# Inverse square roots moved from GpSimd to VectorE, and two instructions of the expert loop moved

## The chip, the cores and the metric

The kernel runs on one core of a Trainium2 chip (trn2). The metric is the device time of one execution in microseconds (us). The core's engines are TensorE (PE), VectorE (DVE), ScalarE (ACT), GpSimd (POOL) and SyncE (SP, which here only issues the transfers of the large weights). They run independently and are ordered by semaphores.

## What is computed

Two blocks over a sequence of 256 tokens of width 1024, in float32. The first block has two layers, each with three layer norms and a mixture of 16 experts; the second has one layer with four root-mean-square norms (the last on the output) and a mixture of its own:

```python
for l in range(DEPTH):                       # DEPTH = 2
    q, k, v, r, a_low, u, v_sgu = split_proj(x @ w_in[l])
    y_gla = gla_group(...)                   # o * rsqrt(mean(o*o) + RMS_EPS), gain, silu(r)
    y_sgu = sgu_group(...)                   # layer norm of v per group, spatial mixing
    h = concatenate([y_gla, y_sgu]) @ w_out[l]
    x = layer_norm(DN_ALPHA * x + h, ln_g[l, 0], ln_b[l, 0])
    x = layer_norm(DN_ALPHA * x + mem_xattn(x, mem, ...), ln_g[l, 1], ln_b[l, 1])
    x = layer_norm(DN_ALPHA * x + grouped_moe(x, ...), ln_g[l, 2], ln_b[l, 2])
...
# mixture: every token has two of 16 experts (FF = 512)
    h = silu(xt @ w_gate[e]) * (xt @ w_up[e])
    y = y + gate[:, e:e + 1] * (h @ w_down[e])
...
# second block: attention and a state-space mixer
    u = u * rsqrt(mean(u * u) + EPS)         # per group, state-space norm
    x = x + (gate_a * y_a + gate_b * y_b) @ w_out
    x = x + hier_moe(rms_norm(x, ffn_norm_g), ...)
    x = x + sigmoid(x @ w_ple_gate) * (p @ w_ple_proj)
return rms_norm(x, final_norm_g)
```

## The kernel before

**Split weights.** Matmuls keep float32 accuracy with high and low parts. Every weight passes in units of 128x1024 elements: SyncE loads two units with one transfer, ScalarE copies a unit to its high part (`split`, line 1217), VectorE subtracts to get its low part (`split`, line 1523), and TensorE uses both. Six units (`SPLIT`) can be in flight: ScalarE may write unit n when unit n-6 is used. Each engine executes in the order in which its function issues. A call such as `split(4)` therefore stands in both engines' order by hand.

**Roots.** There are fourteen inverse square roots: in each of two layers one for the norm of v, one for the norm of the attention output and three for layer norms, and four in the second block. VectorE adds epsilon and raises `var_ready` (`root_inverted`, line 1546), GpSimd waits for it and raises to the power -0.5 in place (`root`, line 566), and VectorE waits for `rstd_ready` (`root_ready`, line 1552). In `layer_norm` (line 1556) this wait stands behind the first multiply, in the norm of v behind eight multiplies (line 1828). GpSimd's other work in that part is to issue transfers of gains and biases (`load_norm`), each behind the norm that used the ones before (`normed`).

**Links.** `link` (line 34) gives an instruction a semaphore and makes the engine wait for it before the next one: the next instruction reads what this one wrote.

**The mixture.** Each token picks two experts, and at most 64 rows per expert are gathered (`experts_own`). For expert e, the orders are as follows.
- TensorE: `gate_up(e, 0)`, `add(e-2)` (output of an earlier expert added to the sums, lines 852 to 863), `gather` for an expert four to seven ahead (only while e < 12), `gate_up(e, 1)` (line 824), then three of four `down(e-1, k)` (line 850), `slots_turned(e)` (line 841), the fourth `down`, and `hidden_turned` (line 833). `slots_turned` waits for ScalarE's copy of gate and up (`gu_copied`), because it writes into the same bank.
- ScalarE: `silu(e-1)`, two splits, `hidden(e-1)` (line 1285, waits for VectorE's `product`), two splits, `packed` (line 1275, only while e < 12), four splits, the copy of gate and up (line 1289), two splits, the copy of the turned slots into `spread` (`places_turned`, line 1293), two splits, `output(e-1)` (line 1298).
- VectorE: selection masks for four experts (`choose`, line 1737, in experts 0, 4 and 8), `product(e-1)` (line 1743), two splits, `hidden(e-1)` (line 1747), two splits, eight splits, `output(e-1)` (line 1752) and `slot_gates(e)` (line 1759), which waits for `spread` (`spread_copied`). ScalarE's `output(e)` waits for it (`gates_copied`).

Splits of iteration e on both engines are the last two units of up(e), the four of down(e-1), the four of gate(e+1) and the first two of up(e+1).

**Names in the timelines.** A tile `stats` holds all the small statistics. `L1567` and `L1580` are the additions of epsilon in the two norms, `L1571` and `L1573` the two multiplies of a layer norm, `L1584` the product of a root-mean-square norm, `L1852` the state update of the linear attention, which `L1011` on TensorE reads, and `L1877` the product behind the attention output's root.

Of the kernel before, what the change touches and what calls it, by code (L numbers as in the profile page):

```python
# [46 lines left out]
def build(nc, a, out):  # L47
# [186 lines left out]
    with ExitStack() as ctx:  # L234
# [16 lines left out]
        with ExitStack() as dense_only:  # L251
# [23 lines left out]
        exponent = sb("exponent", [P, 8])  # L275
# [14 lines left out]
            arg_ready arg_exp var_ready rstd_ready stored picks_ready routed tok_high tok_low residual_ready""".split()  # L290
# [148 lines left out]
        def minus_half(*shape):  # L439
            n = 1  # L440
            for k in shape:
                n *= k
            dims = " ".join("abc"[:len(shape)])
            return exponent[:, 0:n].rearrange(f"p ({dims}) -> p {dims}", **dict(zip("abc", shape)))

# [74 lines left out]
        def _(pool):  # L520
# [17 lines left out]
            chain.link(nc.gpsimd.memset(exponent[:], -0.5))  # L538
# [25 lines left out]
            roots = 0  # L564

            def root(v):

                nonlocal roots
                roots += 1
                pool.wait_ge(S["var_ready"], roots)  # L570
                nc.gpsimd.tensor_tensor(v, v, minus_half(*v.shape[1:]), ALU.pow).then_inc(S["rstd_ready"], 1)

# [18 lines left out]
            for l in range(DEPTH):  # L591
                if l:
                    pool.wait_ge(S["normed"], TT * 3 * l)
                    load_layer(l)
                root(v_rstd)
                root(o_rs)
                for k in range(3):
                    root(rstd)
                    load_norm(3 * l + k + 1)
            root(rstd)  # L600
            load_norm(3 * DEPTH + 1)
            root(u_rs)
            load_norm(3 * DEPTH + 2)
            pool.wait_ge(S["m2_ready"], TT)
            pool.dma_start(p_tok, a["p_2"][0, 0].rearrange("(t p) n -> p t n", p=P)).then_inc(S["p_loaded"], 16)
            root(rstd)
            load_norm(3 * DEPTH + 3)
            root(rstd)
# [3 lines left out]
        def _(pe):  # L612
# [186 lines left out]
            def experts_own(m):  # L799
# [75 lines left out]
                for e in range(NE + 2):  # L875
                    if 0 < e < NE:
                        pe.wait_ge(gu_copied[m], e)
                        pe.wait_ge(spread_copied[m], e)
                    if e < NE:
                        gate_up(e, 0)  # L880
                    if e >= 2:
                        add(e - 2)
                    if e < NE - QUAD:
                        pe.wait_ge(picks_made[m], e // QUAD + 2)
                        pe.wait_ge(x_packed[m], GROUPS + e)
                        gather(e // QUAD + 1, e % QUAD, YS)
# [622 lines left out]
        def _(dve):  # L1509
# [5 lines left out]
            roots = 0  # L1515
# [30 lines left out]
            def root_inverted(ins):  # L1546

                nonlocal roots
                roots += 1
                ins.then_inc(S["var_ready"], 1)  # L1550

            def root_ready():

                dve.wait_ge(S["rstd_ready"], roots)

            def layer_norm(k, src, splits=0, arrived=None):
# [10 lines left out]
                root_inverted(V.tensor_scalar(rstd, mean_var[:, :, 1:2], LN_EPS, None, ALU.add))  # L1567
                split(splits)
                dve.wait_ge(S["norm_loaded"], norm_need[k])
                for t in range(TT):  # L1570
                    link(V.scalar_tensor_tensor(src[:, t, :], src[:, t, :], mean_var[:, t, 0:1], norm_p[:, 0, :], ALU.subtract, ALU.mult))  # L1571
                    root_ready()
                    V.scalar_tensor_tensor(x[:, t, :], src[:, t, :], rstd[:, t, :], norm_p[:, 1, :], ALU.mult, ALU.add).then_inc(S["normed"], 1)  # L1573

            def rms_norm(k, src, dst, scratch):

                for t in range(TT):
                    i = V.scalar_tensor_tensor(scratch[:, t, :], src[:, t, :], 1.0 / D, src[:, t, :], ALU.mult, ALU.mult, accum_out=rstd[:, t, :])
                link(i)
                root_inverted(V.tensor_scalar(rstd, rstd, RMS_EPS, None, ALU.add))  # L1580
                root_ready()
# [147 lines left out]
            def experts_own(m):  # L1729
# [38 lines left out]
                for e in range(NE + 1):  # L1768
# [9 lines left out]
                    if e < NE:  # L1778
                        split(8)
                    if e:  # L1780
                        output(e - 1)
                    if e < NE:
                        slot_gates(e)
                split(4)

            for l in range(DEPTH):
# [36 lines left out]
                root_inverted(V.tensor_scalar(v_rstd, v_mv[:, :, :, 1:2], LN_EPS, None, ALU.add))  # L1823
# [6 lines left out]
                root_ready()  # L1830
# [40 lines left out]
                root_inverted(V.tensor_scalar(o_rs, o_ms, 1.0 / DV, RMS_EPS, ALU.mult, ALU.add))  # L1871
                root_ready()
# [177 lines left out]
            root_inverted(V.tensor_scalar(u_rs, u_ms, float(SGR) / D, RMS_EPS, ALU.mult, ALU.add))  # L2050
            root_ready()
# [58 lines left out]
```

## Time and profile before

| | us |
|---|---|
| median of three runs | 1741.81 |
| lowest and highest | 1739.1, 1753.14 |
| the profiled execution | 1741.81 |
| its span | 1739.8 |
| TensorE busy | 1532.9 |
| VectorE busy | 1282.3 |
| ScalarE busy | 1119.2 |
| GpSimd busy | 53.3 |

The span runs from the first to the last instruction of the profiled execution; what a run takes beyond it lies around the program. Busy time of an engine is the sum over its instructions, which overlap a little at their ends, so the distance from one start to the next is the safer measure inside a chain. A timeline gives for each instruction its start, its duration, the engine, the source line, the operation, the tile written and those read, and in brackets the engine's idle time ahead of it with what ended that. Neighbouring instructions of one line are merged, with their number behind an x.

### The profile page before, as it was taken

To read this page: it belongs to the slowest core of one execution; us is meant where nothing else is said; L and a number is where in the kernel's file an instruction comes from. 1 tells how busy PE (TensorE), PEld (TensorE's weight loads), DVE (VectorE), ACT (ScalarE), POOL (GpSimd) and SP (SyncE) were. 2 spreads that over 40 slices of the span, in tenths; PEclk is the share of its full clock that TensorE was granted. 3 is DMA by queue.
4 is the path that set the end of the run, shared out by engine and by line. 5 is a ranking of instruction groups with operands and counts; after the bars stand their busy time and mean duration, and the time that the engine had idled before them with its cause. 6 is when DMAs were issued, how large, how long until landed. Compare 5 with 4: busy or idle time off the path is not lost.

```text
span 1739.8 us, 20807 instructions
## 1 busy us (share of the span) xinstructions
PE 1532.9 (88%) x7971; PEld 1286.4 (74%) x7971; DVE 1282.3 (74%) x1616; ACT 1119.2 (64%) x1335; POOL 53.3 (3%) x82
## 2 busy tenths in 40 slices
PE   7999868999995999976999996788997679999975
PEld 5788746888884788965788884776886568888854
DVE  4756466999995476445999998457655569999963
ACT  4544427999993544424999996257553349999952
POOL 4000000000001000000000000000000000000000
PEclk9999979999997999998999998889998889999988
DMA  9445245999995445433999997234433439999940
GB/s 325 145 170 194 97 169 186 393 390 394 395 395 194 145 146 193 146 121 111 375 391 393 393 394 290 95 124 133 141 116 131 140 132 383 390 391 395 394 188 24
DMA packets 176693, 422.76 MB, mean 243 GB/s; under 512 B 7052, under 2 KB 7216, under 8 KB 176576
## 3 DMA queue, kind: packets, MB, share of 16 engines
q1 hardware_dynamic: 172400, 407.92, 64.3%
q0 software_dynamic: 4176, 13.30, 2.3%
q8 instruction: 70, 1.15, 0.3%
q14 instruction: 47, 0.39, 0.1%
HBM read 420.15 MB, written 1.05 MB: 242 GB/s over the span
## 4 chain that ended last, share of the span: by engine, by line
PE 56%; issue 23%; DVE 14%; ACT 4%; DMA 1%; POOL 1%; DVEq 0%; SPq 0%; POOLq 0%; ACTq 0%
PE ps L626 11%; PE ps L627 10%; PE ps L628 10%; PE ps L824 9%; DVE w_low L1523 8%; PE ps L850 4%; PE ps L861 2%; ACT w_high L1217 2%; PE ps L833 2%; PE ps L811 2%; DMA raw<-in_w_in 1%; PE ps L707 1%; DVE out_low L1752 1%; PE ps L1050 1%; PE ps L1032 1%
## 5 line engine op out<-in xcount | busy, mean ns | idle before, releaser
L1523 DVE TENSOR_TENSOR w_low<-raw,w_high 128x1024 fp32r<-128x1024 f32 x588 | 695.2, 1223 | 292.9 <-ACT w_high L1217 290.7
L1217 ACT ACTIVATE w_high<-raw 128x1024 fp32r<-128x1024 f32 x588 | 599.7, 1056 | 342.0 <-PE ps L628 333.7
L626 PE MATMUL ps<-w_high,act_high 128*128 128x512 f32 x464 | 188.9, 407 | 26.5 <-issue 10.7
L627 PE MATMUL ps<-w_low,act_high 128*128 128x512 f32 x464 | 185.6, 400 | 0.0
L628 PE MATMUL ps<-w_high,act_low 128*128 128x512 f32 x464 | 185.2, 399 | 0.0
L850 PE MATMUL ps<-w_high,hT 128*128 128x512 f32 x384 | 154.6, 403 | 0.5
L850 PE MATMUL ps<-w_low,hT 128*128 128x512 f32 x384 | 153.7, 400 | 0.0
L824 PE MATMUL ps<-w_high,x_odd 128*128 128x512 f32 x384 | 152.3, 397 | 0.0
L824 PE MATMUL ps<-w_low,x_odd 128*128 128x512 f32 x384 | 150.2, 391 | 0.0
L626 PEld LDWEIGHTS ps<-w_high,act_high 128*128 128x128 f32 x464 | 90.4, 195 | 51.2 <-issue 29.2
L1523 DVE TENSOR_TENSOR w_low<-work,w_high 128x1024 fp32r<-128x1024 f32 x96 | 113.2, 1223 | 0.0
L1523 DVE TENSOR_TENSOR w_low<-x_res,w_high 128x1024 fp32r<-128x1024 f32 x90 | 106.1, 1223 | 0.0
L628 PEld LDWEIGHTS ps<-w_high,act_low 128*128 128x128 f32 x464 | 90.1, 194 | 19.8
L627 PEld LDWEIGHTS ps<-w_low,act_high 128*128 128x128 f32 x464 | 90.6, 195 | 18.5
L1217 ACT ACTIVATE w_high<-work 128x1024 fp32r<-128x1024 f32 x96 | 95.8, 1046 | 0.7 <-DMA work<-in_w_down 0.3
L833 PEld LDWEIGHTS ps<-work 128*128 128x128 f32 x768 | 93.0, 192 | 3.7
L626 PE MATMUL ps<-act_high,w_high 128*128 128x256 f32 x288 | 84.7, 294 | 7.1 <-ACT work L1241 4.6
L833 PE MATMUL ps<-work 128*128 128x64 f32 x768 | 90.9, 271 | 0.0
L1217 ACT ACTIVATE w_high<-x_res 128x1024 fp32r<-128x1024 f32 x90 | 89.8, 1045 | 0.0
L850 PEld LDWEIGHTS ps<-w_high,hT 128*128 128x128 f32 x384 | 73.7, 192 | 19.1 <-DVE w_low L1523 2.0
L850 PEld LDWEIGHTS ps<-w_low,hT 128*128 128x128 f32 x384 | 73.6, 192 | 15.2
L627 PE MATMUL ps<-act_low,w_high 128*128 128x256 f32 x288 | 83.8, 291 | 0.0
(350 smaller groups left out, 2833.0 us busy)
## 6 DMA issues: line engine op xcount, KB each, us to landing
raw<-in_w_up SPq DMA_DIRECT2D x96, 1024.0 KB, 8.6
raw<-in_w_gate SPq DMA_DIRECT2D x51, 1024.0 KB, 8.9
raw<-in_w_down SPq DMA_DIRECT2D x48, 1024.0 KB, 8.5
work<-in_w_gate SPq DMA_DIRECT2D x45, 1024.0 KB, 8.5
x_res<-in_w_down SPq DMA_DIRECT2D x45, 1024.0 KB, 8.2
raw<-in_w_in SPq DMA_DIRECT2D x44, 1024.0 KB, 6.1
raw<-in_w_out SPq DMA_DIRECT2D x12, 1024.0 KB, 4.9
raw<-in_wk_x SPq DMA_DIRECT2D x8, 1024.0 KB, 5.1
```

The costliest lines, as they stand in the source:

```text
L626: pe.matmul(out, lh, rh, start=first, stop=False)
L627: pe.matmul(out, lh, rl, start=False, stop=False)
L628: return pe.matmul(out, ll, rh, start=False, stop=last)
L707: i = pe.transpose(dst[:, c, :], src[:, t, c * P:c * P + P], ident[:])
L811: i = pe.matmul(dst[:, part, c * QUAD * OWN:(c + 1) * QUAD * OWN], x_tok[part][:, t, c0:c0 + P], picked[q % 2][:, t, :, 0, :], start=(t == ...
L824: i = pe.matmul(HS[:, part, :], own_rows(e, 2 * j + c), weights(u, 512 * c, 512 * c + 512)[half_w], start=(j + c + half_w == 0), stop=(j + ...
L833: i = pe.matmul(HS[:, 1, at_f:at_f + OWN], gu_own[:, part * FF + f * P:part * FF + f * P + P], twice, start=True, stop=True)
L850: i = pe.matmul(YS[:, b, :], hT[:, k, :], weights(u, 512 * b, 512 * b + 512)[half_w], start=(k + half_w == 0), stop=(k + half_w == FC))
L861: i = pe.matmul(SUMS[t][:, b, :], spread[:, e % 2, (P + 2 * NE) * t:(P + 2 * NE) * t + P], y[:, 512 * b:512 * b + 512], start=False, stop= ...
L1032: i = pe.matmul(slot_ps(L + f"s{t}")[:, h * T:h * T + T], qT[:, 2 * h + k, t * P:t * P + P], kT[:, 2 * h + k, :], start=(k == 0), stop=(k ...
L1217: A(split_unit(n)[0], raw_unit(n), ACT.Copy).then_inc(high_ready, 1)
L1523: V.tensor_tensor(split_unit(n)[1], raw_unit(n), split_unit(n)[0].bitcast(F32), ALU.subtract).then_inc(low_ready, 1)
```

## The change

Three things change. The inverse roots are computed on VectorE by `rsqrt`: an integer shift and an integer multiply-add give a first value, and three steps of Newton's method refine it. Each of its twelve operations is linked, and so is the addition of epsilon ahead of it. The semaphores and the constant for GpSimd go. In `rms_norm` the factor 1/D moves from the squares into the addition. On TensorE, `slots_turned` now comes after two `down` instead of three. On VectorE, `slot_gates(e)` now stands between the halves of the eight splits instead of behind `output(e-1)`. GpSimd's order keeps its `load_norm` calls, and the last gain's load now comes ahead of the load of p.

```diff
-            def root(v):
-                roots += 1
-                pool.wait_ge(S["var_ready"], roots)
-                nc.gpsimd.tensor_tensor(v, v, minus_half(*v.shape[1:]), ALU.pow).then_inc(S["rstd_ready"], 1)
...
-                root(v_rstd)
-                root(o_rs)
-                for k in range(3):
-                    root(rstd)
-                    load_norm(3 * l + k + 1)
-            root(rstd)
+                load_norm(3 * l + 1)
+                load_norm(3 * l + 2)
+                load_norm(3 * l + 3)
             load_norm(3 * DEPTH + 1)
-            root(u_rs)
             load_norm(3 * DEPTH + 2)
+            load_norm(3 * DEPTH + 3)
             pool.wait_ge(S["m2_ready"], TT)
             pool.dma_start(p_tok, ...)
-            root(rstd)
-            load_norm(3 * DEPTH + 3)
-            root(rstd)
...
-                        for k in range(FC - 1):
+                        for k in range(2):
                             down(e - 1, k)
                     if e < NE:
                         pe.wait_ge(gu_copied[m], e + 1)
                         pe.wait_ge(turner_ready[m], 1)
                         slots_turned(e)
                     if 0 < e <= NE:
-                        down(e - 1, FC - 1)
+                        for k in range(2, FC):
+                            down(e - 1, k)
...
+            def rsqrt(at, count):
+                v = st[:, at:at + count]
+                y, h, q = (st[:, 640 + 8 * k:640 + 8 * k + count] for k in range(3))
+                yi = y.bitcast(mybir.dt.int32)
+                link(V.tensor_scalar(yi, v.bitcast(mybir.dt.int32), 1, None, ALU.logical_shift_right))
+                link(V.tensor_scalar(yi, yi, -1.0, float(0x5F3759DF), ALU.mult, ALU.add))
+                link(V.tensor_scalar(h, v, -0.5, None, ALU.mult))
+                for k in range(3):
+                    link(V.tensor_tensor(q, y, y, ALU.mult))
+                    link(V.tensor_tensor(q, q, h, ALU.mult))
+                    link(V.scalar_tensor_tensor(v if k == 2 else y, q, 1.5, y, ALU.add, ALU.mult))
...
-                root_inverted(V.tensor_scalar(rstd, mean_var[:, :, 1:2], LN_EPS, None, ALU.add))
+                link(V.tensor_scalar(rstd, mean_var[:, :, 1:2], LN_EPS, None, ALU.add))
+                rsqrt(28, TT)
                 split(splits)
                 dve.wait_ge(S["norm_loaded"], norm_need[k])
                 for t in range(TT):
                     link(V.scalar_tensor_tensor(src[:, t, :], src[:, t, :], mean_var[:, t, 0:1], norm_p[:, 0, :], ALU.subtract, ALU.mult))
-                    root_ready()
                     V.scalar_tensor_tensor(x[:, t, :], ...).then_inc(S["normed"], 1)
...
                     if e < NE:
-                        split(8)
+                        split(4)
+                        slot_gates(e)
+                        split(4)
                     if e:
                         output(e - 1)
-                    if e < NE:
-                        slot_gates(e)
```

The norm of v, the attention output's norm, `rms_norm` and the state-space norm change in the same way as `layer_norm`: a linked addition and `rsqrt` for `root_inverted`, and no `root_ready`.

## Rows read from the trace of the kernel before

**Rows 1.** The page: busy time, share of the span and instructions of each engine.

```profile
PE 1532.9 (88%) x7971; PEld 1286.4 (74%) x7971; DVE 1282.3 (74%) x1616; ACT 1119.2 (64%) x1335; POOL 53.3 (3%) x82
```

**Rows 2.** Table by stretches: length; PE, PEld, DVE, ACT, POOL busy; clock; DMA; GB/s.

```profile
427.62:443.53 15.91, 15.91 (x85) 13.52 (x84) 15.91 (x17) 15.39 (x20) 0.00 (x0) 1.00 1.04 393
...
495.95:511.49 15.54, 15.28 (x75) 12.39 (x74) 15.54 (x17) 14.27 (x17) 0.00 (x0) 1.00 1.05 395
```

**Rows 3.** Timeline, VectorE in a layer norm ahead of a mixture.

```profile
236.04 0.17 DVE L1567 TENSOR_SCALAR stats<-stats 128x2 f32<-128x2 f32 x1
236.12 1.28 DVE L1571 SCALAR_TENSOR_TENSOR gate_a<-gate_a,stats,norm_params 128x1024 f32<-128x1024 f32 x1
...
238.08 1.28 DVE L1573 SCALAR_TENSOR_TENSOR x_res<-gate_a,stats,norm_params 128x1024 f32<-128x1024 f32 x1 [0.69 <-POOL stats L571]
```

**Rows 4.** Timeline, VectorE in the router: four linked small operations.

```profile
257.15 0.56 DVE L1611 TENSOR_TENSOR stats<-stats 128x2 f32<-128x2 f32 x3
257.75 0.17 DVE L1612 TENSOR_TENSOR stats<-stats 128x8 f32<-128x8 f32 x1
```

**Rows 5.** Timeline, VectorE in two root-mean-square norms.

```profile
1094.23 2.48 DVE L1584 SCALAR_TENSOR_TENSOR work<-x_res,stats,norm_params 128x1024 f32<-128x1024 f32 x2 [1.56 <-DMA norm_params<-in_mix_norm_g]
...
1382.47 0.17 DVE L1580 TENSOR_SCALAR stats<-stats 128x2 f32<-128x2 f32 x1
...
1383.47 2.48 DVE L1584 SCALAR_TENSOR_TENSOR work<-x_res,stats,norm_params 128x1024 f32<-128x1024 f32 x2 [0.83 <-POOL stats L571]
```

**Rows 6.** Timeline, linear attention: its states, their readers in both layers, its norm.

```profile
74.33 2.20 DVE L1852 SCALAR_TENSOR_TENSOR gate_a<-gate_a,stats,ps 64x128 f32<-64x128 f32 x6
...
76.73 1.10 PE L1011 MATMUL ps<-gate_a,gate_b 64*64 64x128 f32 x32
...
86.65 2.16 DVE L1877 SCALAR_TENSOR_TENSOR work<-ps,stats,xbc 128x128 f32<-128x128 f32 x8 [1.76 <-POOL stats L571]
...
617.22 1.10 PE L1011 MATMUL ps<-gate_a,gate_b 64*64 64x128 f32 x32 [1.21 <-issue]
```

**Rows 7.** Timeline, VectorE in the first mixture.

```profile
283.63 4.63 DVE L1523 TENSOR_TENSOR w_low<-raw,w_high 128x1024 fp32r<-128x1024 f32 x4 [1.02 <-ACT w_high L1217]
...
288.46 0.42 DVE L1743 TENSOR_TENSOR work<-work,ps 128x256 f32<-128x256 f32 x1
...
400.45 1.42 DVE L1737 TENSOR_TENSOR picked_odd<-slot_no,stats 128x256 fp32r<-128x256 f32 x4
...
442.69 4.63 DVE L1523 TENSOR_TENSOR w_low<-raw,w_high 128x1024 fp32r<-128x1024 f32 x4
...
448.43 0.15 DVE L1759 TENSOR_REDUCE stats<-spread 128x1 f32<-128x2 f32 x1
448.49 0.41 DVE L1743 TENSOR_TENSOR work<-work,ps 128x256 f32<-128x256 f32 x1
...
464.44 0.41 DVE L1743 TENSOR_TENSOR work<-work,ps 128x256 f32<-128x256 f32 x1
```

**Rows 8.** Timeline, ScalarE in the first mixture.

```profile
284.44 0.40 ACT L1293 ACTIVATE spread<-ps 128x288 fp32r<-128x288 f32 x1
...
290.23 0.41 ACT L1285 ACTIVATE hT<-work 128x256 fp32r<-128x256 f32 x1
...
299.93 0.41 ACT L1293 ACTIVATE spread<-ps 128x288 fp32r<-128x288 f32 x1
...
440.71 1.00 ACT L1289 ACTIVATE work<-ps 128x1024 f32<-128x1024 f32 x1
441.61 2.00 ACT L1217 ACTIVATE w_high<-raw 128x1024 fp32r<-128x1024 f32 x2
443.51 0.39 ACT L1293 ACTIVATE spread<-ps 128x288 fp32r<-128x288 f32 x1
...
448.94 0.42 ACT L1285 ACTIVATE hT<-work 128x256 fp32r<-128x256 f32 x1
```

**Rows 9.** The chain that ended last: start, length, line, in the first mixture.

```profile
423.62 2.81 PE ps L850 x12
```

More of the change, by code:

```diff
@@ L274, in build @@
         slot_no = sb("slot_no", [P, OWN])
-        exponent = sb("exponent", [P, 8])
         csT = W2[0:SH, HB * 384:HB * 384 + T]
@@ L289, in build @@
             conv_done xbc_ready dt_soft dt_ready e_ready m_ready u_ready usq_ready m2_ready
-            arg_ready arg_exp var_ready rstd_ready stored picks_ready routed tok_high tok_low residual_ready""".split()
+            arg_ready arg_exp stored picks_ready routed tok_high tok_low residual_ready""".split()
         S = {n: sem(n) for n in names}
@@ L437, in stat @@
             return flat.rearrange(f"p ({dims}) -> p {dims}", **dict(zip("abcd", shape)))
[L439 to L444, printed above, removed]
         bn, mean_var, rstd = stat(0, TT, 2, 6), stat(24, TT, 2), stat(28, TT, 1)
@@ L537, in _ @@
             chain.link(nc.gpsimd.iota(slot_no[:], [[1, OWN]], base=0, channel_multiplier=0, allow_small_or_imprecise_dtypes=True))
-            chain.link(nc.gpsimd.memset(exponent[:], -0.5))
             nc.gpsimd.memset(st[:], 0.0).then_inc(S["consts_ready"], 1)
@@ L562, in load_mix_params @@
                     pool.dma_start(dst, bcast(vec[l], 512)).then_inc(S["mixp_loaded"], 16)
-            roots = 0
-            def root(v):
-                nonlocal roots
-                roots += 1
-                pool.wait_ge(S["var_ready"], roots)
-                nc.gpsimd.tensor_tensor(v, v, minus_half(*v.shape[1:]), ALU.pow).then_inc(S["rstd_ready"], 1)
             def load_norm(k):
@@ L1514, in _ @@
             turned = 0
-            roots = 0
             def split(count):
@@ L1544, in tiles_low @@
                                           high[:, :, at].bitcast(F32), ALU.subtract), name)
[L1546 to L1554, printed above, removed]
+            def rsqrt(at, count):
[9 more added lines that the diff above has]
+                    link(V.scalar_tensor_tensor(v if k == 2 else y, q, 1.5, y, ALU.add, ALU.mult))
             def layer_norm(k, src, splits=0, arrived=None):
@@ L1577, in rms_norm @@
                 for t in range(TT):
-                    i = V.scalar_tensor_tensor(scratch[:, t, :], src[:, t, :], 1.0 / D, src[:, t, :], ALU.mult, ALU.mult, accum_out=rstd[:, t, :])
+                    i = V.scalar_tensor_tensor(scratch[:, t, :], src[:, t, :], 1.0, src[:, t, :], ALU.mult, ALU.mult, accum_out=rstd[:, t, :])
                 link(i)
-                root_inverted(V.tensor_scalar(rstd, rstd, RMS_EPS, None, ALU.add))
-                root_ready()
+                link(V.tensor_scalar(rstd, rstd, 1.0 / D, RMS_EPS, ALU.mult, ALU.add))
+                rsqrt(28, TT)
                 dve.wait_ge(S["norm_loaded"], norm_need[k])
@@ L1822, in _ @@
                 link(i)
-                root_inverted(V.tensor_scalar(v_rstd, v_mv[:, :, :, 1:2], LN_EPS, None, ALU.add))
+                link(V.tensor_scalar(v_rstd, v_mv[:, :, :, 1:2], LN_EPS, None, ALU.add))
+                rsqrt(128, TT * SG)
                 dve.wait_ge(S["mixp_loaded"], 64 * (l + 1))
@@ L1829, in _ @@
                 link(i)
-                root_ready()
                 for t in range(TT):
@@ L1870, in _ @@
                     link(V.tensor_reduce(o_ms[:, t, :], osq[:, t].rearrange("p b (a n) -> p b a n", a=PAIRS), AX, ALU.add))
-                root_inverted(V.tensor_scalar(o_rs, o_ms, 1.0 / DV, RMS_EPS, ALU.mult, ALU.add))
-                root_ready()
+                link(V.tensor_scalar(o_rs, o_ms, 1.0 / DV, RMS_EPS, ALU.mult, ALU.add))
+                rsqrt(48, TT * GH)
                 for t in range(TT):
@@ L2049, in _ @@
             dve.wait_ge(S["usq_ready"], 1)
-            root_inverted(V.tensor_scalar(u_rs, u_ms, float(SGR) / D, RMS_EPS, ALU.mult, ALU.add))
-            root_ready()
+            link(V.tensor_scalar(u_rs, u_ms, float(SGR) / D, RMS_EPS, ALU.mult, ALU.add))
+            rsqrt(624, TT * SGR)
             dve.wait_ge(S["norm_loaded"], norm_need[3 * DEPTH + 1])
```

## The prediction

> **What bounds the kernel now.** The page comes first: over the span TensorE is the busiest engine, VectorE and ScalarE follow, and GpSimd is nearly empty [rows 1]. Those shares are means over two kinds of stage, so the table by stretches comes next. In an expert that still gathers tokens for a later one, TensorE is busy for all of its 15.91 us and VectorE too, with ScalarE at 15.39; in one of the last four, which gather nothing, VectorE is busy for 15.54 of 15.54 us and TensorE for 15.28 [rows 2]. In the experts three engines therefore run with no slack, and what decides is which wait closes a round. There are 48 such experts (16 in each of three mixtures). Outside them the matmuls wait for VectorE only at the norms. The timelines of these places give the remaining rows, in the order of the sum below.
>
> **Part 1: fourteen inverse roots move from GpSimd to VectorE.** Removed is, for each, the hand-over to GpSimd, one `pow` there and the hand-over back. Added are twelve small VectorE operations (three to start, nine for three refinement steps), each of which waits for the one before, and a wait behind the addition of epsilon, so thirteen spacings. The trace has the same kind of chain in the router: three linked operations on 128x2 elements and the start of the next lie 257.15 to 257.75, so 0.20 us each [rows 4]. The integer operations (a shift, and an int32 multiply-add) are in no row; I take them at the same price. Their lower bound is the one unlinked neighbour in the rows, 0.08 us from the addition to the next instruction [rows 3]. So a root costs 13 x 0.20 = 2.6 us on VectorE; its bounds are 13 x 0.08 = 1.0 and, if an integer operation took double, 3.0.
>
> This bound is also where a rule of the Trainium skill stands against the sum. The page "VectorE: DVE Perf Modes", section "The DRAIN you can't avoid", says that a chain of VectorE operations with a semaphore after each takes as long as one with a single semaphore at the end. If the links are free in that sense, the chain runs at the unlinked pace and all of part 1 shrinks as in the third rival below. Here the rows speak for 0.20 against 0.08, so the sum goes by 0.20.
>
> What of it lies on the path:
> - *Layer norms in front of a mixture and at the start of a layer (4).* The addition starts at 236.04, the first multiply at 236.12 beside the `pow`, and the second multiply, which makes x, at 238.08 [rows 3], that is 2.04 us after the addition. Afterwards it is 2.60 + 1.31 (the first multiply and its link) = 3.9. TensorE waits for x. 4 x 1.9 = 7.5 us.
> - *Root-mean-square norms (4).* From the addition to the product 1.00 us now (1382.47 to 1383.47), and 2.6 afterwards. This is the one ahead of the second block's router; I price the state-space norm and the last one, which are chained in the same way, alike: 3 x 1.6 = 4.8. At the first one the product waited 1.56 us for a transfer of the gain, until 1094.23 [rows 5]. Its addition thus began 1.56 + 0.17 earlier, at 1092.5; afterwards 1092.5 + 2.6 = 1095.1, so 0.9. The factor 1/D that moves from the squares into the addition adds no instruction.
> - *The norm of v in each of two layers.* Today the `pow` hides behind eight multiplies. Afterwards VectorE is 2.6 - 0.08 = 2.5 us later from there on, and what is late next is the state of the linear attention: its last updates start at 74.33 and take 2.20, to 76.53, and TensorE reads the states at 76.73, a slack of 0.2. In the second layer TensorE already sat idle 1.21 us ahead of the same matmuls [rows 6]. So 2.3 + 2.5 = 4.8. Other TensorE work does not cover it: the matmuls are issued in order.
> - *The norm of the attention output (2).* VectorE idled 1.76 us for the `pow` [rows 6], of some 1.9 between addition and product; 2.6 in its place is 0.7 more. Between nothing (if the transposes that read the result come later anyway) and 0.7 each I take 0.3: 2 x 0.3 = 0.6.
> - *Layer norm behind the mixer output (2).* TensorE has column work of another projection there, and six split units ahead. I price it at nothing; without that cover it would be 2 x 2.5 = 5.
>
> Part 1 is 7.5 + 4.8 + 0.9 + 4.8 + 0.6 = 18.6 us. The dropped `pow` frees GpSimd, which nobody was waiting for otherwise: its norm loads wait for `normed` as before, so they start no earlier. The load of p moves behind the last gain's load, some 280 us ahead of its reader: nothing.
>
> **Part 2: `slot_gates` moves into the middle of eight splits.** It costs 0.06 us itself, from 448.43 to the product at 448.49 [rows 7]. What matters is its wait, for ScalarE's copy into `spread`. In a middle expert VectorE reaches the new place at 442.69, where the last four splits start [rows 7], and the copy starts at 443.51 and takes 0.39 [rows 8]. So it waits 1.2 us. Behind it in VectorE's queue stand four splits, `output` and the product of gate and up. For that product ScalarE waits (`hidden`), and after `hidden` ScalarE has eight splits, the pack, the copy of gate and up and then again the copy into `spread`. This is a closed round through two engines that did not exist before, and shifting an engine can't absorb it. Its length:
> - ScalarE from `hidden` to the end of the `spread` copy, in a stretch without idle time: 290.23 to 299.93 + 0.41 = 10.11 [rows 8];
> - hand-over 0.04 (a product from 448.49 that takes 0.41 [rows 7], and `hidden` at 448.94 [rows 8]), `slot_gates` 0.06, then four splits and `output`, 442.69 to 448.43 = 5.74, the product 0.41 [rows 7], hand-over 0.04.
>
> Together 16.40 us against 15.91 now. In two of eleven intervals VectorE also builds four selection masks between `output` and product, 1.42 [rows 7]. Before, the eleven intervals from the first product (288.46) to the twelfth (464.44) [rows 7] took 175.98 us; now 11 x 16.40 + 2 x 1.42 = 183.2, so 7.3 more. The last four intervals have no pack, a copy as wide as that of gate and up and so about 0.95 less on ScalarE: 15.45, under VectorE's own 15.54, so no change. At the start the first `slot_gates` must wait for a copy that ends at 284.84 [rows 8], where four splits began at 283.63 [rows 7]: 284.9 + 4.6 = 289.5 for the first product instead of 288.46, 1.0 more. That is 8.3 a mixture, and 3 x 8.3 = 25 us. The bounds: nothing, if VectorE finds the copy done, and 16.6 a round (some ScalarE stretches show hand-overs of 0.2 more), which is 3 x 10.5 = 32.
>
> **Part 3: `slots_turned` goes ahead of the third `down` instead of the fourth.** Nothing is added. It waits for ScalarE's copy of gate and up, which now has eight `down` matmuls of cover (2.81 / 12 x 8 = 1.87 us [rows 9]) instead of twelve. That copy (1.00 us [rows 8]) stands behind a split which needs the last `up` unit used (0.95 a split, from two between 441.61 and 443.51 [rows 8]). It ends no sooner than 0.95 + 1.0 and some 0.25 of matmul tail and hand-overs, 2.2, after the last `up` matmul. TensorE stalls 0.3 to 0.7 an expert, and its round is 15.91 + 0.35 = 16.26. That is under 16.40, so it is hidden in part 2's round; alone it would cost 33 x 0.35 = 12. What it gives, an earlier `spread`, is not used: ScalarE still has two splits between its two copies.
>
> **Sum.** 18.6 + 25 = 43.6 us on a span of 1739.8. The profiled execution took 1741.81 in all, 2.0 around its span, and is itself the median of the three runs shown. 1741.8 + 43.6 = 1785.4; I say 1786.
>
> **Rivals.**
> 1. *The wait at `slot_gates` is absorbed.* VectorE, once 1.2 us late, stays so and finds the copy done. For it: in the last four experts it would. Against it: the closed round of 16.40, while VectorE waited on ScalarE there for nothing before. Time: 1741.8 + 18.6 = 1760.
> 2. *TensorE's clock gives way.* The stalls of part 3 break an unbroken stream. If the granted clock fell to 0.95 in the 33 gathering experts, each would take some 0.75 more. Against it: the clock is 1.00 in both stretches of [rows 2], and in the second TensorE is idle for 0.26. Time: 1786 + 25 = 1811.
> 3. *Not slower.* The small chain runs at the unlinked 0.08 us and the reordered mixture has no closed round. Part 1 is then 4 x 0.3 + 0.8 + 1.0 = 3.0, and the mixture can fall no lower than VectorE's own work, 11 x 15.54 + 2 x 1.42 = 173.8 instead of 176.0, so -7 in all. Time: 1738 to 1745. It decides if a linked operation follows its neighbour in under 0.1 us. Against it stand [rows 4]. No row leaves room for 1% faster.
> 4. *Only the mixtures slow down,* the chain being cheap: 1741.8 + 3 + 25 = 1770.
>
> **How the numbers follow.** Forecast 0.66, rival 1 0.12, rival 2 0.08, rival 3 0.10, rival 4 0.04. The range goes from 1762, just inside rival 1, to 1802 (both upper bounds of parts 1 and 2: 1786 + 7 + 5 and some clock loss). About 1% is what a measurement of this kernel can tell from no change, so over 1759 counts as slower: the forecast, rivals 2 and 4 and more than half of rival 1, 0.85. Same is rival 3 and the rest, 0.13. Faster keeps 0.02.
>
> **What the new profile would show.** Part 1: thirteen starts of 0.20 us behind each epsilon, no GpSimd operation there, and x 1.9 us later. Part 2: VectorE idle ahead of `slot_gates` for 0.5 to 1.3 us in experts 1 to 11, ending with the copy into `spread`, ScalarE idle some 1.2 ahead of `hidden`, and rounds of 16.4, with 17.8 where masks are built and 15.5 in the last four. Part 3: TensorE idle 0.3 to 0.7 ahead of `slots_turned`. The prediction is wrong if the rounds stay at 15.9, or if the int32 operations show another duration than their neighbours.

## Result and profile after

| | before | after |
|---|---|---|
| time, median of 4 runs | 1746.43 us (1739.1 to 1753.14) | 1800.58 us (1796.67 to 1802.6) |
| profiled execution: span | 1739.8 us | 1796.8 us |
| mean granted TensorE clock | 0.943 | 0.939 |

The kernel is slower: ratio 1.0308 (95% interval 1.0255 to 1.0362), which is 54 us; between the two profiled spans it is 57.0 us.

First the page of the kernel after (busy time, and the granted clock in 40 slices). It answers to [rows 1].

```profile
PE 1549.1 (86%) x7971; PEld 1290.1 (72%) x7971; DVE 1311.1 (73%) x1784; ACT 1120.5 (62%) x1335; POOL 32.7 (2%) x67
PEclk9999979999996999987999998889997899999988
```

The busy times tell little of a loss of 57 us. The waits of the kernel after name the places (engine, line, what it waited for: us in total, times, longest).

```profile
ACT hT L1262 <- DVE work L1722: 66.0, 44, 3.1
PEld ps L817 <- ACT work L1266: 54.6, 48, 2.6
PE ps L817 <- ACT work L1266: 33.8, 48, 2.2
DVE stats L1738 <- ACT spread L1270: 38.2, 38, 2.3
```

Three engines wait for each other inside the experts: ScalarE for the product of gate and up, `slots_turned` (L817) for ScalarE's copy, and `slot_gates` (L1738) for the copy into `spread`.

**VectorE's timeline after**, at a layer norm, at the first expert of a mixture and in a middle one (start, duration, engine, line, operation, then idle time and what ended it):

```profile
239.58 0.17 DVE L1546 TENSOR_SCALAR stats<-stats 128x2 f32<-128x2 f32 x1
239.78 0.17 DVE L1527 TENSOR_SCALAR stats<-stats 128x2 int32<-128x2 int32 x1
239.99 0.17 DVE L1528 TENSOR_SCALAR stats<-stats 128x2 int32<-128x2 int32 x1
...
241.96 0.16 DVE L1533 SCALAR_TENSOR_TENSOR stats<-stats 128x2 f32<-128x2 f32 x1
242.16 1.29 DVE L1551 SCALAR_TENSOR_TENSOR gate_a<-gate_a,stats,norm_params 128x1024 f32<-128x1024 f32 x1
243.48 1.28 DVE L1552 SCALAR_TENSOR_TENSOR x_res<-gate_a,stats,norm_params 128x1024 f32<-128x1024 f32 x1
...
289.21 0.15 DVE L1738 TENSOR_REDUCE stats<-spread 128x1 f32<-128x2 f32 x1 [2.27 <-ACT spread L1270]
...
361.36 0.41 DVE L1722 TENSOR_TENSOR work<-work,ps 128x256 f32<-128x256 f32 x1
...
372.13 0.16 DVE L1738 TENSOR_REDUCE stats<-spread 128x1 f32<-128x2 f32 x1 [0.94 <-ACT spread L1270]
372.20 4.62 DVE L1499 TENSOR_TENSOR w_low<-raw,w_high 128x1024 fp32r<-128x1024 f32 x4
376.74 1.28 DVE L1731 SCALAR_TENSOR_TENSOR out_low<-ps,stats,out_high 128x1024 fp32r<-128x1024 f32 x1
377.93 0.41 DVE L1722 TENSOR_TENSOR work<-work,ps 128x256 f32<-128x256 f32 x1
```

The norm answers to [rows 3]: from the addition (239.58) to the first multiply (242.16) 2.58 us, to the one that makes x (243.48) 3.90. The integer operations start 0.20 to 0.21 us apart like their f32 neighbours, as the links of [rows 4] do. In the expert, VectorE now idles 0.94 us ahead of `slot_gates`, and the round from product to product is 377.93 - 361.36 = 16.57 us. The 15.91 of [rows 2] is a round of TensorE, which before was 15.9 to 16.1 in every gathering expert behind the first two; from product to product this interval took 15.54 before (353.36 to 368.90), because VectorE, late from its masks, was catching up. The sum of the eleven intervals, in the table below, is the fair comparison.

**ScalarE's timeline after**, the same round:

```profile
361.80 0.42 ACT L1262 ACTIVATE hT<-work 128x256 fp32r<-128x256 f32 x1 [1.20 <-DVE work L1722]
...
364.10 1.03 ACT L1252 ACTIVATE act_high<-ps 128x1024 fp32r<-128x1024 f32 x1
...
368.90 1.00 ACT L1266 ACTIVATE work<-ps 128x1024 f32<-128x1024 f32 x1
...
371.70 0.40 ACT L1270 ACTIVATE spread<-ps 128x288 fp32r<-128x288 f32 x1
...
378.38 0.42 ACT L1262 ACTIVATE hT<-work 128x256 fp32r<-128x256 f32 x1 [1.20 <-DVE work L1722]
```

**TensorE's timeline after**: the states of the linear attention (L988), then the same round (L787 gathers, L826 is `down`, L817 `slots_turned`, L809 `hidden_turned`), then a place at the start of the third mixture:

```profile
78.74 1.56 PE L988 MATMUL ps<-gate_a,gate_b 64*64 64x128 f32 x28 [2.37 <-issue]
...
363.65 0.40 PE L787 MATMUL ps<-picked_even,aux_low 128*128 128x256 f32 x2
...
369.19 0.39 PE L826 MATMUL ps<-w_low,hT 128*128 128x512 f32 x1
369.95 0.53 PE L817 MATMUL ps<-turner,picked_odd 128*128 128x288 f32 x2 [0.37 <-ACT work L1266]
370.33 0.39 PE L826 MATMUL ps<-w_high,hT 128*128 128x512 f32 x1
...
1483.87 0.53 PE L817 MATMUL ps<-turner,picked_even 128*128 128x288 f32 x2 [2.16 <-ACT work L1266]
...
1486.78 3.51 PE L809 MATMUL ps<-work 128*128 128x64 f32 x16
```

The copy of gate and up ends at 368.90 + 1.00 = 369.90 and `slots_turned` starts at 369.95. Between two `down` matmuls without it lie 0.23 us, so it could have started at 369.42: 0.53 us lost, and about 0.1 more until the next `down`, 0.38 behind it instead of 0.27 (e6 below). In the two rounds of each mixture that follow VectorE's masks TensorE idles 1.5 us there, and in the first round 2.16.

The pack (364.10) starts as the last gathering matmul ends (363.65 + 0.40). The split behind it starts 0.99 us later, as in e3 below, where the pack waited for TensorE (357.79 to 358.78), and not 0.90 as in the round before, where it did not (347.62 to 348.52). So TensorE holds ScalarE back there by a little. From `hidden` to the end of the copy into `spread` ScalarE takes 371.70 + 0.40 - 361.80 = 10.30 us, where the forecast had 10.11.

**The chain of waits after**, up to the product at 361.36 with which that round starts, goes through ScalarE and VectorE and not through TensorE, and does so in the following rounds too:

```profile
355.12 0.41 ACT spread L1270
355.53 0.02 issue
355.55 0.15 DVE stats L1738
355.70 4.54 DVE w_low L1499 x4
360.24 1.20 DVE out_low L1731
361.44 0.34 DVE work L1722
```

**Stretches after** (us, busy time of PE, PEld, DVE, ACT and POOL with the number of instructions, granted clock, DMA share, GB/s): the middle round, and the 13.8 us from 2.84 us behind the first product, in the first and in the third mixture.

```profile
361.36:377.93 16.57, 16.20 (x84) 13.47 (x83) 15.63 (x17) 15.38 (x18) 0.00 (x0) 1.00 1.01 370
...
296.66:310.46 13.80, 11.64 (x59) 9.15 (x58) 12.76 (x13) 13.09 (x16) 0.00 (x0) 1.00 1.02 371
...
1478.00:1491.80 13.80, 11.64 (x45) 9.34 (x44) 12.75 (x13) 11.40 (x14) 0.00 (x0) 0.76 1.01 373
```

In the middle round every engine has slack (16.20 of 16.57 is the most), which is the mark of a loop of waits. At the start of the third mixture the granted clock was 0.76 on the mean, so the lower of its two levels (1.2 and 2.4 GHz) for about half of the 13.8 us, behind TensorE's stall of 2.16 us; the sixteen small matmuls of L809 took 3.51 us there and 1.89 elsewhere. The first and second mixture have the same stall of 2.16 us (at 302.53 and 862.29) and kept a clock of 1.00. The kernel before stalls 1.29 us in this place and has a clock of 1.00 (1434 to 1448).

The mixtures are best compared by the time from the first product to the twelfth (the eleven intervals that gather) and from there to the sixteenth. All are differences of starts in VectorE's timelines; the kernels below are the experiments.

| us | first to twelfth, mixtures 1, 2, 3 | twelfth to sixteenth |
|---|---|---|
| before | 175.98, 175.97, 175.94 | 62.18, 62.17, 62.16 |
| after | 184.65, 184.67, 188.39 | 62.36, 62.98, 62.40 |
| e2: part 2 alone | 183.35, 183.35, 183.35 | 62.18, 62.16, 62.16 |
| e3: part 3 alone | 181.96, 181.97, 182.56 | 62.36, 62.36, 62.35 |
| e4: parts 2 and 3 | 186.17, 184.58, 185.21 | 62.36, 62.36, 62.35 |
| e5: `slot_gates` one split later | 176.28, 176.28, 176.23 | 62.19, 62.18, 62.19 |
| e6: part 3, copy earlier | 176.52, 176.51, 176.52 | 62.18, 62.18, 62.18 |
| e7: before, copy earlier | 175.32, 175.29, 175.30 | 62.38, 63.52, 62.18 |
| e9: after, both waits opened | 176.50, 176.49, 176.47 | 62.19, 62.18, 62.19 |
| e10: parts 1 and 2 | 183.34, 183.35, 183.32 | 62.19, 62.19, 62.19 |
| e11: parts 1 and 3 | 181.95, 183.55, 184.13 | 62.37, 62.37, 62.38 |

So of the 57.0 us, 8.67 + 8.70 + 12.45 = 29.8 lie in the gathering experts, where the forecast had 21.9, and 27.2 everywhere else, where it had 18.6 + 3.

### The profile page after: what moved, and what is told of

Its sections match the earlier page's. It is cut to its first block, busy times and chain, and to the rows that moved or that the text cites. A ratio compares the mean times of both kernels' runs of the same rounds, so it can differ in the third digit from the quotient of the medians.

```text
span 1796.8 us, 20954 instructions
## 1 busy us (share of the span) xinstructions
PE 1549.1 (86%) x7971; PEld 1290.1 (72%) x7971; DVE 1311.1 (73%) x1784; ACT 1120.5 (62%) x1335; POOL 32.7 (2%) x67
## 4 chain that ended last, share of the span: by engine, by line
PE 41%; DVE 31%; ACT 20%; issue 6%; DMA 1%; DVEq 0%; ACTq 0%
DVE w_low L1499 18%; ACT w_high L1194 14%; PE ps L602 11%; PE ps L603 10%; PE ps L604 10%; DVE out_low L1731 3%; ACT work L1266 1%; PE ps L800 1%; PE ps L683 1%; PE ps L826 1%; PE ps L787 1%; ACT x_odd L1252 1%; PE ps L1027 1%; ACT spread L1270 1%; PE ps L1009 1%
## 5 line engine op out<-in xcount | busy, mean ns | idle before, releaser
L826 PE MATMUL ps<-w_high,hT 128*128 128x512 f32 x384 | 156.0, 406 | 0.1
L826 PE MATMUL ps<-w_low,hT 128*128 128x512 f32 x384 | 155.2, 404 | 0.0
L809 PEld LDWEIGHTS ps<-work 128*128 128x128 f32 x768 | 94.7, 194 | 4.1
L809 PE MATMUL ps<-work 128*128 128x64 f32 x768 | 92.5, 274 | 0.0
L826 PEld LDWEIGHTS ps<-w_high,hT 128*128 128x128 f32 x384 | 74.2, 193 | 18.2 <-DVE hT L1726 0.9
L826 PEld LDWEIGHTS ps<-w_low,hT 128*128 128x128 f32 x384 | 74.2, 193 | 15.8
L604 PE MATMUL ps<-act_high,w_low 128*128 128x256 f32 x288 | 84.4, 293 | 0.0
```

The lines of the kernel that those rows point to most:

```text
L604: return pe.matmul(out, ll, rh, start=False, stop=last)
L809: i = pe.matmul(HS[:, 1, at_f:at_f + OWN], gu_own[:, part * FF + f * P:part * FF + f * P + P], twice, start=True, stop=True)
L826: i = pe.matmul(YS[:, b, :], hT[:, k, :], weights(u, 512 * b, 512 * b + 512)[half_w], start=(k + half_w == 0), stop=(k + half_w == FC))
```

## Experiments

No kernel leaves out work of the computation. The median of before on the chip of e1 to e4 was 1751.27 us, on that of e5 to e8 1748.27, on that of e9 to e11 1750.47.

**The three parts, each alone.** e1 has the new roots in the old order of the mixture. e2 and e3 leave the roots alone; their edits against the kernel before are

```diff
 e2 (VectorE)
-                        split(8)
+                        split(4)
+                        slot_gates(e)
+                        split(4)
                     if e:
                         output(e - 1)
-                    if e < NE:
-                        slot_gates(e)
 e3 (TensorE)
-                        for k in range(FC - 1):
+                        for k in range(2):
                             down(e - 1, k)
...
                         slots_turned(e)
                     if 0 < e <= NE:
-                        down(e - 1, FC - 1)
+                        for k in range(2, FC):
+                            down(e - 1, k)
```

> Part 1 alone: the fourteen roots on VectorE, the expert loop as before. The forecast's theory says plus 18.6 us (7.5 in the four layer norms around the mixtures, 5.7 in the root-mean-square norms, 5.4 in the linear attention), so about 1765 against 1746, with expert rounds of 15.9. The rival that the small chain is cheap says plus 3. From the trace of the changed kernel a third reading is possible: the places outside the mixtures add up to some 26, not 18.6 (57.0 less 8.7, 8.7 and 12.4 inside the three, and what their starts take), because TensorE's matmuls run at the lower clock for longer behind longer waits; that reading says plus 23 to 28.

Measured: 1768.23 us, 1.0105 (1.0072 to 1.0138), so +18.4 us by the ratio, with 13 to 24 in its interval. Each mixture's rounds are as before: its sixteen products are all late by one amount, 4.1 us in the first, 13.1 in the second, 25.1 in the third. From the addition of epsilon at v to that at the attention output each layer lost 2.55 us. The profiled spans differ by 23.0 us; 5.6 of these lie in one stretch (the last section) in which kernels with the old roots scatter as much. So the cost is there, it lies outside the mixtures, and its size agrees with 18.6. The interval does not exclude the third reading, some 23 us, but it excludes the 3 us of a cheap chain.

> Part 2 alone: slot_gates between the halves of the eight splits, all else as before. The theory of the closed round says rounds of 16.4 to 16.6 us in experts 1 to 11 (17.8 where masks are built), 15.6 in the last four, and plus 8.3 to 9.7 a mixture, 25 to 29 in all. The rival that the wait is absorbed says rounds of 15.9 and a change of under 3 us. The 3.9 us lost once in the third mixture of the changed kernel should be missing here if it came from TensorE's early stall in part 3.

Measured: 1772.21 us, 1.0121 (1.0088 to 1.0154), +21 us. VectorE's timeline of e2:

```profile
353.81 0.41 DVE L1743 TENSOR_TENSOR work<-work,ps 128x256 f32<-128x256 f32 x1
...
364.40 0.16 DVE L1759 TENSOR_REDUCE stats<-spread 128x1 f32<-128x2 f32 x1 [0.76 <-ACT spread L1293]
...
370.20 0.41 DVE L1743 TENSOR_TENSOR work<-work,ps 128x256 f32<-128x256 f32 x1
```

The round is 16.39 us. The wait is not absorbed; it recurs in every round, and the eleven intervals grow by 7.4 us in every mixture. This excludes the first rival.

> Part 3 alone: slots_turned ahead of the third down, all else as before. The forecast worked out a TensorE round of 15.91 + 0.35 = 16.26, hence plus 12 us if part 3 stands alone. A rival: ScalarE has idle time (0.5 us a round) and comes earlier relative to TensorE, so that the stall vanishes: plus 0 to 2. The opposite rival: ScalarE's copy keeps its place behind four splits, TensorE stalls 0.6 to 0.8 us each time, plus 20 to 25.

Measured: 1766.23 us, 1.0090 (1.0057 to 1.0124), +15.8 us, between the theories (the interval goes from 10 to 22). The eleven intervals of the three mixtures grew by 18.6 us together. TensorE's timeline of e3, then ScalarE's, then the chain of waits:

```profile
362.88 0.39 PE L850 MATMUL ps<-w_low,hT 128*128 128x512 f32 x1
363.65 0.53 PE L841 MATMUL ps<-turner,picked_odd 128*128 128x288 f32 x2 [0.37 <-ACT work L1290]
364.01 0.40 PE L850 MATMUL ps<-w_high,hT 128*128 128x512 f32 x1
```

```profile
357.79 1.03 ACT L1276 ACTIVATE act_high<-ps 128x1024 fp32r<-128x1024 f32 x1 [0.85 <-PE ps L811]
...
362.59 1.00 ACT L1290 ACTIVATE work<-ps 128x1024 f32<-128x1024 f32 x1
```

```profile
357.79 0.95 ACT act_high L1276
...
363.65 0.53 PE ps L841 x2
...
373.34 0.95 PE ps L811 x8
...
374.32 0.94 ACT act_low L1276
```

This is a second closed round, which the prediction did not have. TensorE stalls for ScalarE's copy; so its next gathering is late; the pack (`act_high`) waits 0.85 us for the gathering; the four splits and the copy behind the pack are then late too, and the copy is what TensorE waits for. Pack to end of copy is 363.59 - 357.79 = 5.80; the rest, in the chain, is TensorE's work from `slots_turned` (363.65) to the end of the gathering, which the next pack follows at 374.32. So the round is 374.32 - 357.79 = 16.53 us. From product to product it shows as 16.53, 17.91, 15.54 and 16.22, again because VectorE catches up behind its masks; the mean loss in the first two mixtures is 5.98 / 11 = 0.54 us a round.

> Parts 2 and 3 together, roots as before. If the round through VectorE and ScalarE is the longest and covers TensorE's stall, this costs what part 2 costs alone (25 to 29 us), plus at most a few for one lost stretch at the lower clock; then part 3 adds nothing on top. If the two stalls add, it is the sum of e2 and e3. With e1 it must give the whole change: about 54.

Measured: 1781.21 us, 1.0178 (1.0144 to 1.0212), +31 us. Part 3 is not hidden behind part 2. It adds 1.2 to 2.8 us to the eleven intervals of each mixture, 5.9 in all, of some 9 us (1781.21 - 1772.21); the remaining 3 are not located.

**The place of the wait, and of the copy.** e5 puts `slot_gates` one split later than e2. e6 is e3 with ScalarE's copy of gate and up one split earlier; e7 is the kernel before with that same edit.

```diff
 e5 (VectorE, against e2)
-                        split(4)
+                        split(5)
                         slot_gates(e)
-                        split(4)
+                        split(3)
 e6 against e3, and e7 against before (ScalarE)
-                        split(4)
+                        split(3)
                         gate_up(e)
-                        split(2)
+                        split(3)
                         places_turned(e)
                         split(2)
```

> Part 2 alone, but one split later: slot_gates behind the fifth of the eight splits, not the fourth. In the closed round VectorE then has three splits instead of four behind it, 1.14 us less: 16.40 - 1.14 = 15.26, under TensorE's 15.91, so the theory says rounds of 15.9, no wait ahead of slot_gates or one under 0.2 us, and no change against the kernel before (under 3 us). If the cost came from something else in the move, such as the output being later relative to slot_gates or an added wait as such, it stays near the 21 to 25 us of e2.

Measured: 1750.41 us, 1.0025 (1.0004 to 1.0047). In VectorE's timeline of e5 `slot_gates` follows its split without idle time:

```profile
360.50 1.22 DVE L1523 TENSOR_TENSOR w_low<-raw,w_high 128x1024 fp32r<-128x1024 f32 x1
361.63 0.15 DVE L1759 TENSOR_REDUCE stats<-spread 128x1 f32<-128x2 f32 x1
```

One split fewer (1.13 us) between the wait and the product shortens the loop from 16.39 to a worked-out 15.26 us, under the old round of 15.91, and the cost is gone but for 0.3 us a mixture (0.25% of the whole, 4 us). It was the length of the loop, not the wait as such, that cost 21 us.

> Part 3 alone, with ScalarE's copy of gate and up moved ahead of its fourth split (three splits, the copy, three splits in place of four and two). The copy then ends about 0.95 us sooner, 1.25 after the last up matmul, which the eight down matmuls (1.87) cover. If part 3 costs through that copy, the stall ahead of slots_turned and the 0.9% of e3 vanish. If it is the order of the matmuls as such, or the later hidden_turned, they stay.

Measured: 1751.63 us, 1.0024 (1.0000 to 1.0049). TensorE's timeline of e6 shows no idle time at `slots_turned`:

```profile
362.71 0.40 PE L850 MATMUL ps<-w_low,hT 128*128 128x512 f32 x1
362.94 0.43 PE L841 MATMUL ps<-turner,picked_odd 128*128 128x288 f32 x2
363.21 0.40 PE L850 MATMUL ps<-w_high,hT 128*128 128x512 f32 x1
```

The eleven intervals are 0.54 us a mixture longer than before, where e3's were 5.98 to 6.62 longer. So the copy behind the fourth split is the cause of all but a tenth of what part 3 alone costs in the mixtures.

> The kernel before with only that copy ahead of the fourth split. Today TensorE waits for it 0.5 us in the three rounds where masks are built and 1.1 to 1.3 in the first two; this wait should go. At best the rounds with masks fall from 16.2 to 16.0 and VectorE's own work (15.54, plus 1.4 with masks) becomes the bound: minus 1 to minus 6 us in all. If nothing on the path waits for the copy, no change. A loss is possible if the fourth split, which comes 0.9 later, makes VectorE wait.

Measured: 1746.77 us, 0.9996 (0.9972 to 1.0020). The few waits for the copy that the kernel before had are gone and its eleven intervals are 0.65 us shorter a mixture, while the last four are 0.2 and 1.3 longer in two of the three; the whole shows neither. The earlier copy by itself is no gain, so what e6 recovered is part 3's cost and not a gain from elsewhere.

**Three more steps in each root**, nine linked operations more than e1.

```diff
-                for k in range(3):
+                for k in range(6):
...
-                    link(V.scalar_tensor_tensor(v if k == 2 else y, ...))
+                    link(V.scalar_tensor_tensor(v if k == 5 else y, ...))
```

> Part 1 alone with six refinement steps instead of three: nine more linked operations of 0.20 us in each of fourteen roots, 1.8 us each. If the chain is what part 1 costs, it costs again in the same places: 4 layer norms, 4 root-mean-square norms, 2 norms of v and 2 attention outputs, 12 x 1.8 = 21, with up to 2 more where the layer norm behind the mixer output loses its cover; so 1.05% + 1.25% = about 2.3%. If part 1's cost were the lost overlap with GpSimd alone and not the length of the chain, it stays at 1.05%.

Measured: 1793.94 us, 1.0280 (1.0235 to 1.0326): more than expected. The spans of e8 and e1 differ by 28.4 us, and 14 roots with 9 x 0.20 = 1.8 us each are 25.2. So the cost follows the length of the chain. The four roots that I had taken as nearly covered, those of the attention output and of the norm behind the mixer in both layers, do not stay covered: from the addition at the attention output to the addition of the norm ahead of the mixture, both layers together, the kernels with the old root took 302.3 to 304.2 us, those with three steps 304.7 to 306.4, and e8 310.5, which is 4.7 over e1, where four chains without any cover would add 7.2. (Single places cannot be told apart: with the same old roots one of them took 49.55 us in e2 and 51.25 in e3.) Of what is left over, 2.7 us are e1's own: from the norm of the last mixture to the final norm it took 348.1 us, where the kernel before took 350.7 and e8 354.5.

**Combinations.** e9 is the kernel after with the edits of e5 and e6. e10 leaves out part 3, e11 leaves out part 2.

> The changed kernel with all three parts, but slot_gates behind the fifth split and ScalarE's copy of gate and up ahead of its fourth split. If the two waits are all that parts 2 and 3 cost, this is part 1 alone: 1.05% over the kernel before, about 1766, rounds of 15.9. If parts 2 and 3 cost something that is neither wait, it lies between that and the 3.1% of the change.

Measured: 1772.39 us, 1.0136 (1.0098 to 1.0175): what e1 alone costs, and 0.3% more, as e5 and e6 showed each.

> The changed kernel with slots_turned back behind the third down (parts 1 and 2). If part 3 were hidden in part 2's round, as forecast, this would be the whole change again, plus 3.1%. If TensorE's round with part 3 (16.5 to 16.6) is the longer one and part 2's is 16.40, it is e1 plus e2, plus 2.2 to 2.3%, with rounds of 16.40.

Measured: 1791.32 us, 1.0245 (1.0206 to 1.0284).

> The changed kernel with slot_gates back at the end (parts 1 and 3). The sum of e1 and e3 is plus 1.9 to 2.0%, rounds of 16.5 on the mean of four, with no wait ahead of slot_gates.

Measured: 1786.82 us, 1.0221 (1.0182 to 1.0260).

e1 and e2 add up to 2.26% and e10 has 2.45; e1 and e3 to 1.95% and e11 has 2.21. The parts add within the intervals. The whole kernel (1.0308) is 0.6% above e10, and the spans differ by 1796.8 - 1788.5 = 8.3 us: that is part 3 on top of the rest, about as in e4. In e11 the second and third mixture took 183.55 and 184.13 us where e3 took 181.97 and 182.56; in both the granted clock was 0.88 behind the first stall (see rival 2 below). No kernel here is faster than before.

## Why the prediction was right or wrong

**Direction and sum.** Slower was right, and so was the order of the parts. The forecast of 1786 us falls 14.6 short of 1800.58. Against the span it was 43.6 for 57.0. One step failed: part 3 was taken as hidden in part 2's round and stands in the sum as nothing. Parts 1 and 2 without it (e10) cost 2.45% of 1750.47, 42.9 us, with 36 to 50 in the interval, and the forecast for the two was 43.6; the whole kernel's span is another 8.3 us longer.

**Part 1, 18.6 us: right within what the runs can tell** (e1: 18.4, between 13 and 24). The root is 13 spacings and took 2.58 to 2.64 us; x came 3.90 us after the addition, as forecast; the states of the linear attention came 2.37 us late for TensorE [rows 6] where 2.3 was forecast. Linked operations on 128x2 and 128x8 elements followed each other at 0.20 us, thirteen times in a root, and the third and fourth rivals, which wanted them under 0.1, fall with that. The Trainium skill ("VectorE: DVE Perf Modes", "The DRAIN you can't avoid") says that a VectorE chain with a semaphore after every operation takes no longer than one with a single semaphore at the end. The traces do not bear this out for such small operations, as far as they can show it: no small chain runs without links here, and the nearest rows, single unlinked neighbours, lie 0.06 and 0.08 us apart [rows 7] [rows 3]. The pieces without cover were right too: each layer lost 2.55 us between the addition at v and the one at the attention output. The places taken as covered (0.6 us in all) cost about 2 us by the ranges given at e8, in runs that scatter by as much.

**Part 2, 25 us: right in mechanism, and in size within the noise.** The round was forecast as 16.40 and is 16.39 in e2; the eleven intervals as +7.3 and are +7.4. By the ratio e2 cost 21 us in all, and the interval, 15 to 27 us, holds the 25. Between the profiled executions of before and e2 the stretches from the norm ahead of a mixture to its last product grew by 25.1 us together, but that they meet the forecast is in part luck: the 1.0 us priced for the start of each mixture came as -0.8, 2.6 and 1.1, in a stretch that differs between executions by as much. The kernel after shows 16.57 because part 3 sits on top.

**Part 3, 0 us: wrong.** Two things failed in "TensorE stalls 0.3 to 0.7 an expert, and its round is 15.91 + 0.35 = 16.26. That is under 16.40, so it is hidden in part 2's round":
- *The size.* The copy was put 2.2 us behind the last `up` matmul; in the kernel after it is 369.90 against the last `up`, started at 367.32 and followed by `down` at 367.55: 2.35. With the hand-over and the slower start of the next `down` the loss is 2.35 + 0.05 - 1.87 + 0.1 = 0.6 us, in the stated range and not at the 0.35 that was taken. TensorE's own round became 15.91 + 0.6 = 16.5, which is over 16.40; e3 shows it as 16.53. The comparison that decided the term had a margin of 0.14 us and an error of 0.25.
- *The loop.* The loss was treated as TensorE's alone. e3 shows it to be a round through ScalarE's pack, which puts the stall back in the next expert.

Part 3 thus gave 16.57 instead of 16.39 in a middle expert, 1.3 us in the eleven intervals of each of the first two mixtures, and 5.0 in the third, of which 3.2 are the clock's (next paragraph).

**The clock (rival 2): a step of it happened, now and then.** Its price of 0.75 us an expert did not come: the middle round has a clock of 1.00. What part 3 also does is lengthen TensorE's stall in the first round of a mixture: 1.29 us before, 2.16 in the kernel after and e4, 2.55 in e3 and e11. In these four kernels, twelve mixtures, the granted clock fell behind that stall in four: the third of the kernel after (0.76 over 13.8 us), the first of e4, the second and third of e11 (0.88 each), and in none of e3. In the other 27 mixtures on record, with stalls there of 1.6 us or less, it never fell in that place. So the longer stall brings the lower level in some mixtures and not in others; that it is the cause is likely by these counts and not shown, and what decides in which was not tried. The cost shows at the start of the mixture: its second interval took 19.92 us in the kernel after against 16.74 in the third mixture of e4, so 3.2 us, and the eleven intervals of the other three mixtures are 1.6 us longer each than the like without it.

**Still open.** The 8.3 us of span between e10 and the whole kernel are found in the gathering intervals: 184.65 + 184.67 + 188.39 less 3 x 183.34 is 7.7, of which 3.2 is the lower clock and 4.5 the longer rounds. But the three parts' ratios give 18.4 + 21 + 9 = 48 us, and the whole 54; the intervals of the ratios, 5 to 6 us to either side, allow that, and whether the parts cost more together was not settled. Nor were the 27.2 us outside the gathering intervals, where the forecast had 21.6, taken apart; some 2 of the difference are the roots taken as covered.

## What to carry to other kernels

When an instruction that waits for another engine moves ahead of work which that engine itself waits for, add up the whole loop (both engines' work and the hand-overs) and compare it with the present round: e2 and e5 differ by one split, and 16.39 against 15.26 decided between 21 us and 4. Do this for every pair of engines that the change ties together, the pair behind a "small" stall too, and where two rounds lie within a few tenths of each other take neither as hidden. Here a chain of n linked tiny VectorE operations cost n x 0.20 us, and was cheap only where other work covered all of it.

## What the runs showed of the hardware that was not expected

**The same work at another clock in another execution.** Stretches of the kernel before and of e7, from the first root-mean-square norm to the state-space norm, where the two have the same instructions (columns as in the table of stretches above):

```profile
1093.00:1315.00 222.00, 195.98 (x1154) 170.13 (x1154) 131.97 (x206) 114.78 (x156) 1.22 (x3) 0.92 0.38 126
```

```profile
1097.00:1326.00 229.00, 202.52 (x1154) 174.76 (x1154) 131.94 (x206) 114.73 (x156) 1.33 (x3) 0.89 0.37 122
```

VectorE and ScalarE were busy equally long, TensorE 6.5 us longer at a clock of 0.89 instead of 0.92, and the stretch is 7 us longer. From addition to addition e5 took 229.4 us there, e3 228.3, e1 227.7, but the profiled execution of the kernel after 222.7, like that of before (222.1). These 7 us are half as much as the 14 by which single runs of the kernel before scatter (1739.1 to 1753.14), and they are why the experiments are read by ratios and by the intervals inside a mixture, and why a difference of two spans alone says little below some 7 us. What sets the clock of such a stretch was not tried.

**GpSimd's `pow` took two different times.** On 128x2 elements, in the kernel before, it took 1.60 to 1.68 us in all six layer norms, where VectorE worked beside it (1.68 at 236.29, beside the first multiply), and 0.71 to 0.72 in the three root-mean-square norms of that size, where VectorE stood idle (0.71 at 1382.73). That the neighbour is the cause fits all nine, and was not tried.
